# A bidirectional mLSTM and pooling block: weight loads cut into 512 KB parts paced by TensorE steps, x loads and transposes reordered

**Profile.** One profiled execution on the slowest core, in us unless ns is written; L12 is line 12 of the kernel. 1 busy time (PEld: TensorE's weight loads), 2 busy tenths in 40 slices (PEclk: granted clock), 3 DMA queues, 4 the chain that ended last, 5 costly groups with the idle time before them and its releaser, 6 DMA issues.

```text
span 852.9 us, 15697 instructions; the slowest of 8 cores (836.6 to 852.9 us)
## 1 busy us (share of the span) xinstructions
PE 685.4 (80%) x5000; PEld 417.2 (49%) x5000; DVE 422.7 (50%) x887; ACT 362.6 (43%) x662; POOL 199.0 (23%) x273
## 2 busy tenths in 40 slices
PE   0697975989487778778776698999999999999665
PEld 0364533645144434334344475666666666666532
DVE  3441422333065767646655353656555655555444
ACT  3353433555154763644634352333444443434421
POOL 6311101112012010000001023333333333333343
PEclk9998887999699999999979899999999999999978
DMA  8936794659747695383998865444534343444311
GB/s 202 157 93 124 154 183 110 104 146 142 164 144 194 181 257 138 121 239 110 226 207 166 208 131 133 147 132 103 163 114 140 126 147 121 139 131 139 118 34 74
DMA packets 114063, 124.96 MB, mean 147 GB/s; under 512 B 64752, under 2 KB 82928, under 8 KB 112960
## 3 DMA queue, kind: packets, MB, share of 16 engines
q1 hardware_dynamic: 104176, 111.08, 48.5%
q0 software_dynamic: 9808, 12.89, 10.8%
HBM read 83.18 MB, written 39.08 MB: 143 GB/s over the span
## 4 chain that ended last, share of the span: by engine, by line
PE 58%; issue 11%; DVE 11%; DMA 5%; ACT 5%; SPq 5%; POOL 3%; DVEq 1%; ACTq 0%; POOLq 0%
PE ps_mm L1464 12%; PE ps_mm L1252 9%; PE ps_mm L1421 8%; PE ps_mm L1268 6%; PE ps_mm L1409 6%; SPq L501 4%; DVE sb_cs L1137 3%; PE ps_pd L1373 3%; DMA sb_w_out<-w_out 2%; PE ps_bb L1360 2%; DMA sb_xt<-xl 2%; ACT sb_hn L974 2%; DVE sb_vaf L1080 1%; PE ps_bb L1357 1%; DVE sb_var L1084 1%
## 5 line engine op out<-in xcount | busy, mean ns | idle before, releaser
L1252 PE MATMUL ps_mm<-sb_ut,sb_w_mx 128*128 128x512 bf16 (+1 forms) x512 | 137.2, 421 | 11.1 <-DMA sb_ut<-sb_xn 5.9
L1137 DVE SCALAR_TENSOR_TENSOR sb_cs<-sb_cs,sb_gd,ps_pd 128x514 f32<-128x514 f32 x112 | 83.9, 749 | 33.4 <-PE ps_pd L1373 28.2
L922 ACT ACTIVATE sb_cb<-sb_cs,sb_gd 128x514 bf16<-128x514 f32 x120 | 85.7, 721 | 11.6 <-DVE sb_cs L1137 11.4
L1252 PEld LDWEIGHTS ps_mm<-sb_ut,sb_w_mx 128*128 128x128 bf16 x512 | 52.7, 106 | 75.0 <-issue 33.1
L867 ACT ACTIVATE sb_mxt<-ps_mm 128x512 bf16<-128x512 f32 (+1 forms) x64 | 37.7, 593 | 103.2 <-PE ps_mm L1252 102.7
L1268 PE MATMUL ps_mm<-sb_mxt,sb_cd 128*128 128x512 bf16 x320 | 79.4, 378 | 2.1 <-ACT sb_ctb L878 1.4
L684 POOL TENSOR_SCALAR sb_ssr<-sb_ssr 128x1 f32<-128x1 f32 x32 | 14.3, 448 | 240.9 <-ACT sb_junk L843 240.5
L940 ACT ACTIVATE sb_px<-ps_mm 128x512 bf16<-128x512 f32 x34 | 20.3, 597 | 105.9 <-PE ps_mm L1409 105.9
L788 POOL TENSOR_TENSOR sb_tt<-sb_tt,sb_c 128x1024 f32<-128x1024 f32 x15 | 31.9, 2127 | 141.6 <-DVE sb_tt L1177 141.6
L1464 PE MATMUL ps_mm<-sb_w_out,sb_ypt 128*128 128x512 bf16 x256 | 62.1, 386 | 2.9 <-DMA sb_w_out<-w_out 2.9
L1464 PE MATMUL ps_mm<-sb_w_out,sb_ym 128*128 128x512 bf16 x256 | 60.5, 379 | 1.6 <-POOL sb_ym L796 1.6
(11 more groups left out here) (155 smaller groups left out, 1171.7 us busy)
## 6 DMA issues: line engine op xcount, KB each, us to landing
sb_xt<-xl SPq DMA_DIRECT2D x32, 512.0 KB, 4.7
sb_oo<-xl SPq DMA_DIRECT2D x16, 512.0 KB, 6.8
out<-sb_oo SPq DMA_DIRECT2D x16, 512.0 KB, 2.9
HF_s<-sb_hf SPq DMA_DIRECT2D x14, 512.0 KB, 5.0
sb_hf<-HF_s SPq DMA_DIRECT2D x14, 512.0 KB, 7.6
VAR_s<-sb_var SPq DMA_DIRECT2D x16, 257.0 KB, 4.0
UT_s<-sb_ut SPq DMA_DIRECT2D x8, 512.0 KB, 5.1
C_s<-sb_ctb SPq DMA_DIRECT2D x4, 1024.0 KB, 7.6
```

The lines of the kernel that those rows point to most:

```text
L922: e.activation(out=k.CB[T % 2][h][:, :, :], in_=k.CS[h][:, :, :], func=AF.Copy, scale=k.GD[:, T - 16, 4 * d + h:4 * d + h + 1]).then_inc(s ...
L1137: op = e.scalar_tensor_tensor(out=k.CS[h][:, :, :], in0=k.CS[h][:, :, :], scalar=scale, in1=k.PD[:, :, 0:257], op0=ALU.mult, op1=ALU.add)
L1252: op = e.matmul(ps[:, 0:n], lhsT=k.WMX[:, kc, cc * 128:(cc + 1) * 128], rhs=k.UT[b % 2][:, kc, 2:2 + n], start=(kc == 0), stop=(kc == 7))
```

**Starting point.**

| | before |
|---|---|
| median of 3 runs (lowest, highest) | 854.51 us (854.39, 855.01) |
| the profiled execution's time | 853.94 us |
| its span, the slowest of 8 cores | 852.9 us (836.6 to 852.9) |
| TensorE matmul, busy | 685.4 us (80%) |
| VectorE, ScalarE, GpSimd, busy | 422.7, 362.6, 199.0 us |
| shares of the chain that ended last | PE 58%, issue 11%, DVE 11%, DMA 5%, ACT 5%, SyncE's queue 5%, POOL 3% |
| SyncE's line 501 (transposes of convolution tiles) in that chain | 4% |
| mean traffic | 147 GB/s |

**Reference program.**

```python
def reference(x, norm_in_g, w_in, pool_w, ..., w_out, norm_out_g):      # x: (4, 4096, 1024) float32
    u = rms_norm(x, norm_in_g[0])
    pool_x, pool_z, m_x, m_z = split(u @ w_in[0], 4)                       # w_in: 1024 x 4096
    y_pool = pool_mixer(pool_x, pool_w[0], pool_scale[0]) * silu(pool_z)   # window means 2/4/8/16 minus self, then 256x256 blocks
    c = silu(centred_depthwise_conv(m_x, conv_w, conv_b))                  # 5 taps
    q, k, v = headwise(c, w_q), headwise(c, w_k), headwise(m_x, w_v)       # 4x4 blocks
    gates = [q, k, v] @ w_gates + b_gates                                  # input gate, log_sigmoid of forget gate
    h = mlstm_chunkwise(forward) + mlstm_chunkwise(backward)               # 4 heads of 256, chunks of 128
    y_m = (norm(h) * mh_norm_w + skip_w * c) * silu(m_z)
    return rms_norm(x + concat([y_pool, y_m]) @ w_out[0], norm_out_g)      # w_out: 2048 x 1024
```

**Patch.** The transposes `ct` of blocks 0 to 3 move from the head of `b_list` to the tiles' own `kv_list`. In `x_list` a tile's load `xdma` is placed right behind the `xn` that frees its buffer, ahead of the turn of x, and `xstat` is placed one tile ahead and behind the turn, where it was two. At the start the table products `cd` and the load of the first projection's weights come later in the list. The weights `px`, `pz`, `mz` (2 MB each in eight parts) and eleven of the output weights' sixteen rows are asked for in parts of 512 KB, each behind a named TensorE step that GpSimd waits for; the other five rows (`wo2`) stand in the list behind the forward scan and wait, as before, for `pz` and `mz` of the last pair. The pool folds `pfold` all go to block 3.

```diff
 def x_list(tiles):
     out = []
     for x in tiles:
-        ahead = [("xstat", x + 2)] if x + 2 < 32 and x not in (3, 4) else []
-        if x == 5:
-            out += [(1.0, [("xstat", 5)]), (1.0, [("xstat", 6)])]
         turn = [("xT", x), ("uTd" if x % 2 else "uTa", x)] if x < N_TPE else [("xtr", x)]
-        more = [("xdma", x + 3)] if 5 <= x + 3 < 32 else []
-        out.append((1.0, [("xn", x)] + ahead))
-        out.append((1.0, turn + more + ([("utst", x // 4)] if x % 4 == 3 and x >= 15 else [])))
+        out.append((1.0, ([("xstat", 5)] if x == 5 else []) + [("xn", x)] + ([("xdma", x + 3)] if 5 <= x + 3 < 32 else [])))
+        ahead = [("xstat", x + 1)] if x + 1 < 32 and x != 4 else []
+        out.append((1.0, turn + ahead + ([("utst", x // 4)] if x % 4 == 3 and x >= 15 else [])))
     return out
+
+
+def pace(name, i):
+
+    if name == "px":
+        return ("mx", 1 + i // 4, 1 + 2 * (i % 4))
+    if name == "pz":
+        return ("mx", 3 + i // 4, 1 + 2 * (i % 4))
+    if name == "mz":
+        return ("conv", 7, i)
+    return ("U", 0, 28 + i // 4, i % 4)
+
+
+WO_ROWS = (12, 13, 14, 15, 9, 10, 11, 0, 1, 2, 3)
+
+
+def paced(steps, names):
+
+    behind = {}
+    for name, n in names:
+        for i in range(n):
+            behind.setdefault(pace(name, i), []).append(("wld", name, i))
+    return [s for st in steps for s in [st] + behind.get(st, [])]
 
 
 def a_list(b):
@@ -57,7 +77,7 @@
         out.append((1.1, [("conv", 0, 7)]))
         return out
     for cc in range(8):
-        out.append((1.7, [("mx", b, cc)] + ([("wld", "mz")] if b == 7 and cc == 7 else [])))
+        out.append((1.7, [("mx", b, cc)]))
     for cc in range(8):
         out.append((1.1, [("conv", b, cc)]))
     if b >= 4:
@@ -69,7 +89,7 @@
 
 
 def kv_list(T):
-    return [(0.5, [("vt", T, 0)]), (0.5, [("vt", T, 1), ("va1", T)] + ([("vrst", T)] if T >= 16 else []))]
+    return [(0.5, ([("ct", T)] if T < 16 else []) + [("vt", T, 0)]), (0.5, [("vt", T, 1), ("va1", T)] + ([("vrst", T)] if T >= 16 else []))]
 
 
 def scan_list(d, T, kv=()):
@@ -98,7 +118,7 @@
 
 def b_list(b):
 
-    out = [(2.0, [("ct", T) for T in range(4 * b, 4 * b + 4)] + [("gate", b), ("gb1", b)]), (3.5, [("gexp", b), ("gln", b)])]
+    out = [(2.0, ([("ct", T) for T in range(4 * b, 4 * b + 4)] if b >= 4 else []) + [("gate", b), ("gb1", b)]), (3.5, [("gexp", b), ("gln", b)])]
     if b < 4:
         out += [(2.0, [("suf", b)]), (0.8, [("gc", b), ("gz", b)]), (1.0, [("gx", b)])]
         for T in range(4 * b, 4 * b + 4):
@@ -111,8 +131,6 @@
     out += kv_list(4 * b)
     for T in range(4 * b, 4 * b + 4):
         out += scan_list(0, T, kv_list(T + 1) if T % 4 != 3 else ())
-        if b == 7 and T < 31:
-            out.append((0.0, [("wld", "out", T - 28)]))
     return out
 
 
@@ -129,7 +147,7 @@
     out += [(0.35, [("band", p + 1, 0)]), (1.75, [("pz", p + 1, 2)]), (0.35, [("band", p + 1, 1)]), (1.75, [("pz", p + 1, 3)])]
     if p == 7:
         return out + [(0.35, [("band", 8, 2)]), (0.35, [("band", 8, 3)])]
-    out += [(0.0, ([("wld", "out", 3)] if p == 14 else []) + [("ldu", p - 1)]), (0.35, [("band", p + 1, 2)]), second[0], (0.35, [("band", p + 1, 3)]), second[1]]
+    out += [(0.0, [("ldu", p - 1)]), (0.35, [("band", p + 1, 2)]), second[0], (0.35, [("band", p + 1, 3)]), second[1]]
     return out + [(1.75, [("mz", p, j)]) for j in range(4)]
 
 
@@ -150,21 +168,17 @@
     if b == 1:
         return [(1.5, [("aq", h), ("aqev", h)]) for h in range(2)] + [(0.5, [("ldpw",)])]
     if b == 2:
-        return [(1.0, [("pws", g)]) for g in range(4)] + [(1.0, [("pfold", i)]) for i in range(4)]
+        return [(1.0, [("pws", g)]) for g in range(4)]
     if b == 3:
-        return [(1.0, [("pfold", i)]) for i in range(4, 16)]
+        return [(1.0, [("pfold", i)]) for i in range(16)]
     return []
 
 
-WEIGHTS_AT = {2: [("wld", "pxT")], 4: [("wld", "pz")]}
-
-
 def order():
-    steps = [("xdma", x) for x in range(5)] + [("cd", 0), ("xstat", 0), ("cd", 1), ("xstat", 1), ("cd", 2)]
+    steps = [("xdma", x) for x in range(5)] + [("cd", 0), ("xstat", 0), ("cd", 1)]
     for x in range(5):
-        steps += [s for _, e in x_list([x]) for s in e] + {0: [("cd", 3)], 1: [("wld", "mx")], 2: [("cd", 4)]}.get(x, [])
+        steps += [s for _, e in x_list([x]) for s in e] + {0: [("cd", 2)], 1: [("cd", 3)], 2: [("wld", "mx"), ("cd", 4)]}.get(x, [])
     for b in range(8):
-        steps += WEIGHTS_AT.get(b, [])
         steps += merged(a_list(b), b_list(b - 1) if b > 0 else [], x_list([x for x in range(4 * b + 5, 4 * b + 9) if x < 32]),
                         fold_lists(b))
         if b == 7:
@@ -174,6 +188,7 @@
         bulk += bulk_list(p)
     share = sum(w for w, _ in bulk) / 16
     steps += merged(b_list(7), bulk_list(15))
+    steps = paced(steps, (("px", 8), ("pz", 8), ("mz", 8), ("out", len(WO_ROWS)))) + [("wld", "wo2")]
     steps += [("ldx", 30), ("ldx", 29)]
     for T in range(31, 15, -1):
         if T >= 17:
...
+            elif a[0] == "wo2":
+                pool.wait_ge("utst1", 80)
+                pool.after("pe", "pz", 15, 3)
+                pool.after("pe", "mz", 15, 3)
+                e.dma_start(out=k.WO[:, 4:9, :], in_=w_out_v[:, 4:9, :], max_dma_last_dim=4096).then_inc(s["c_wo"], 16)
+            else:
+                name, i = a
+                pool.after("pe", *pace(name, i))
+                if name == "px":
+                    e.dma_start(out=k.WPXT[:, i, :], in_=k.w_pxT[i * 128:(i + 1) * 128, :], max_dma_last_dim=4096).then_inc(s["c_wpxt"], 16)
+                elif name == "pz":
+                    if i == 0:
+                        e.dma_start(out=k.BND[:], in_=k.bands[:, :], max_dma_last_dim=4096).then_inc(s["c_bnd"], 16)
+                    e.dma_start(out=k.WPZ[:, i, :], in_=w_in_v[:, i, D:2 * D], max_dma_last_dim=4096).then_inc(s["c_wpz"], 16)
+                elif name == "mz":
+                    pool.after("pe", "mx", 7, 7)
+                    e.dma_start(out=k.WMZ[:, i, :], in_=w_in_v[:, i, 3 * D:4 * D], max_dma_last_dim=4096).then_inc(s["c_wmz"], 16)
+                else:
+                    row = WO_ROWS[i]
                     wait_u(pool, 31)
                     pool.after("dve", "xn", 31)
-                elif part == 2:
-                e.dma_start(out=k.WO[:, k0:k1, :], in_=w_out_v[:, k0:k1, :], max_dma_last_dim=4096).then_inc(s["c_wo"], 16)
+                    if row < 4:
+                        pool.wait_ge("utst0", 64)
+                    e.dma_start(out=k.WO[:, row, :], in_=w_out_v[:, row, :], max_dma_last_dim=4096).then_inc(s["c_wo"], 16)
```

```diff
@@ -1412,7 +1427,7 @@
         elif kind in ("pz", "mz"):
             p, j = a
             u = u_of(pe, k, p)
-            pe.wait_ge("c_w" + kind, 16)
+            pe.wait_ge("c_w" + kind, 128)
```

More of the change, by code:

```diff
@@ L671, in pool_program @@
     w_in_v = k.w_in.rearrange("(kc p) c -> p kc c", p=128)
+    w_out_v = k.w_out.rearrange("(k p) d -> p k d", p=128)
     e.dma_start(out=k.IDB[:], in_=k.ident[:, :], max_dma_last_dim=4096).then_inc(s["c_idb"], 16)
@@ L741, in pool_program @@
                 load_w_mx(pool, k, w_in_v, 3)
[L742 to L750, removed]
-            else:
-                w_out_v = k.w_out.rearrange("(k p) d -> p k d", p=128)
-                part = a[1]
-                if part == 0:
+            elif a[0] == "wo2":
[3 more added lines that the diff above has]
+                e.dma_start(out=k.WO[:, 4:9, :], in_=w_out_v[:, 4:9, :], max_dma_last_dim=4096).then_inc(s["c_wo"], 16)
+            else:
+                name, i = a
[11 more added lines that the diff above has]
+                    row = WO_ROWS[i]
@@ L1394, in pe_program @@
             dt, half = i // 2, i % 2
-            pe.wait_ge("c_wpxt", 16)
+            pe.wait_ge("c_wpxt", 128)
             pe.after("dve", "pws", 3)
@@ L1456, in pe_program @@
             p, t = T // 2, (T % 2) * 128
-            pe.wait_ge("c_wo", 64)
+            pe.wait_ge("c_wo", 16 * (len(WO_ROWS) + 1))
             pe.after("dve", "band", p, 3)
```

**Estimate beforehand.** The prediction took the bound to be a wait in each of the first blocks, TensorE's for GpSimd's suffix sums, not TensorE's work. Its sum, 26 + 9 (clock) - 9 (losses) = 26 us, gave 828 us, range 813 to 844.

**Effect.** New time over old: 1.0159, so slower.

The changed kernel is slower: 869.88 us in the median of four runs, against 854.76 us for the kernel before beside it; the ratio is 1.0159, with an interval of 1.0122 to 1.0197. One of the four, 904.56 us, is an execution in which the cores of one die ran at a lower clock and took longer; the ratios here leave such slow executions out, the medians do not. The profiled execution took 865.38 us; its slowest core has a span of 864.3 us, 11.4 us more than before.

What follows compares the result with a forecast made beforehand.

Steps and rivals of the forecast that it cites:

- state updates that wait for their later transposes: State updates waiting for convolution-tile transposes moved down to their users: a cost of 7 us set against the gain.
- a way to the other side: Transposes near the state updates still take 14 us, TensorE waits in four blocks: minus 35 plus 56, 875 us; slower 0.09.
- a table product on GpSimd ahead of the fifth statistic: At the start, the fifth statistic stands behind another table product: a cost of 2 us.
- a clock that the stalls had lowered: TensorE's clock, 0.83 in the stalled stretch and 0.97 in the next: 3 us back at each of three stalls, 9 us.
- TensorE's wait for the suffix sums: Gate chain, TensorE waiting for GpSimd: about 26 of 29.2 us to go, 3 us left as the chain's own latency.
- The output weights: First output projection: gains nothing, its weights' last five rows still waiting for the same z step of the last pair.
- the 9 us that it set against the gain: Estimated losses: 2 us at the start and 7 us where state updates wait for their later transposes.

**Why the prediction was wrong.**

The forecast was 828 us, faster by 26; the change made the kernel slower, 869.88 us against 854.76 for the kernel before beside it, with a ratio of 1.0159.

**The main cause is the new place of the convolution tiles' transposes on SyncE's queue.** They were moved down to the steps that use them, behind x loads and turns that wait for other engines, and the state update of each of blocks 0 to 3 then waited for them, 31.7 us in all. With only these transposes put back at the head of the gate steps, and all else of the change kept, the kernel took 836.36 us against 852.54 for the kernel before, a ratio of 0.9799: the place is worth 3.6%, about 31 us, which turns the gain into a loss.

**The term that was mis-sized.** The sum had 7 us for state updates that wait for their later transposes. They waited 31.7 us: 3.5, 9.2, 4.5 and 14.5 in blocks 0 to 3. The prediction looked at what the transposes held up, and not at what stands ahead of them in their new place. SyncE's queue took its steps in order; in block 3 three transposes could start only at 234.58 us, behind a load that waited for VectorE, and took 12.23 us; the fourth stood behind a turn and two stores until 251.25 and landed after 5.29 us.

The prediction had named a way to the other side: transposes that still take 14 us and make TensorE wait for all of it in four blocks, 56 us, 875 us in all. It was given too small a chance. The waits were the right place to look, but the price was near twice too high, and the reason was not the one given: the four held the queue for 7.2 to 8.2 us in blocks 0 to 2 and only in block 3 for 15.1 (before, too, only blocks 1 and 3 had them that slow), and the rest of the waits is what stood ahead of them. That 875 comes near the measured time is in part luck, since it had nothing for ScalarE's order or for block 0's clock.

**The start, second in size, was mis-sized too.** The sum had 2 us, for a table product on GpSimd ahead of the fifth statistic. That delay was there, 1.93 us, but the first projection came 7.4 us later, at 39.11 us. The greater part was ScalarE's: the sum of squares of the next x tile was put behind the emptying of the turned tile, and so waited for TensorE's turn of the tile before. With only these two exchanged and the table products left where the change had put them, the first projection began at 32.18 us, and the kernel took 857.78 us, ratio 1.0059: 1.0%, about 8.5 us. In the changed kernel's trace ScalarE stood idle for 6.93 us, emptied a turned tile from 15.10 us on for 1.02, and began the statistic right behind it, at 16.02. The Trainium skill, in "Perfetto Trace Analysis", section "Tensor Engine Instruction (MATMUL, LD_WEIGHTS)", says that ScalarE, VectorE and GpSimd take their instructions strictly in order. The trace agrees.

**The clock: right where the sum looked, and a loss where it did not.** The sum had 9 us back from a clock that the stalls had lowered. With the transposes put back and the statistic exchanged, the same number of matmuls between the gates of blocks 0 and 3 kept TensorE busy for 102.83 us where it had been 110.48, at a granted clock of 0.97 in place of 0.88: 7.7 us came back. But between the first projection and the gate of block 0 the busy time rose from 45.90 to 54.46 us, the clock falling from 0.97 to 0.85. These 8.6 us, which the sum did not have, took it back; the changed kernel lost its clock there too, at 0.83.

**What held.** TensorE's wait for the suffix sums fell from 29.2 to 2.0 us, 27 where 26 had been expected. The order of x loads and statistics is what did it, as the prediction had it. With the transposes back at the head the wait stayed at 2.0 us, and there the tile whose statistic stands ahead of the sums had been asked for before the transposes; with the weights in parts and the old order of x it was 21.9 us. One thing was not run: the new order of x with the weights whole, so that the parts add nothing to it is read from that trace and not shown by a run. With both faults mended the kernel took 827.81 us, against 852.54 for the kernel before, a ratio of 0.9697, which is 26 us of 854. So the expected gain was there, and two orders on two queues took back more than it. That the size equals the forecast's is partly luck: the 9 us that it set against the gain were for the start and the state updates, and what was lost instead was block 0's clock.

**The weights in parts, which gave the change its name, moved nothing by themselves:** 852.95 us, ratio 0.9984 (0.9951 to 1.0018). They did shorten the four transposes of a block, in block 1 from 15.22 to 6.29 us, but what waited behind them waited for the x load that followed: the wait for the suffix sums lost only 7.3 us, and TensorE's folds of the pool weights, all in block 3 now, brought a new wait of 5.6. The output weights are a detail of the same kind. The prediction had no gain there; in the changed kernel TensorE's wait for them, 2.9 us before, was gone, their last part landing after 13.8 us in place of 17.7, but with the parts alone the wait was 3.6 us. So it varies between kernels that load these weights alike, from nothing to 3.6 us in the five here, by as much as it was worth.

**What to carry to other kernels.**

A step on a queue that runs in order, as SyncE's did here, is late or early by what stands ahead of it and what that waits for: before moving one down to its user, read which waits it will then stand behind, and give it room for its full time from there. When a wait is removed by an order of several steps, ask which of the moves does it; here the order of x loads and statistics did, and the moved transposes only cost. A look-ahead is kept only if no step ahead of it on any engine waits for the tile that it looks beyond.

**What the hardware showed that was not expected.**

TensorE's clock fell in block 0 of the changed kernel, while TensorE was busy. Busy time by stretch (length, PE, PEld, DVE, ACT, POOL, granted clock, DMA share, GB/s), first the kernel before:

```profile
53.00:64.00 11.00, 11.00 (x97) 8.41 (x95) 1.88 (x4) 4.83 (x10) 1.17 (x4) 1.00 0.16 49
```

and then the kernel after:

```profile
64.00:69.00 5.00, 4.07 (x23) 3.59 (x25) 0.72 (x2) 0.98 (x3) 0.00 (x0) 0.78 0.29 108
69.00:90.00 21.00, 20.73 (x144) 13.94 (x145) 1.43 (x3) 4.77 (x9) 0.96 (x3) 0.56 0.00 1
```

Both hold the same small float32 products that fold the gate weights. Before, they ran at full clock; after, in a stretch of 21 us with 20.73 us of work, the mean was 0.56, and a projection in it took 3.41 us where one at full clock took 1.73. In the Trainium skill, "TensorE: Matmul & The Clock Gate", section "What's actually happening", the clock has two levels, 1.2 and 2.4 GHz. The trace agrees: the 0.56 is then mostly time at the lower one, and 3.41 us is about twice 1.73. From 28 us to the fall TensorE had waited for normalised x tiles three times, 11.7 us in all, against once and 4.3 us before. But with the two faults mended, two waits and 6.8 us, the clock still was 0.50 from 64 to 69 us and 0.80 from 69 to 90. With only the transposes put back it was 0.61 from 69 to 90, and with the weights in parts alone, x and the start in the old order, it was 1.00 from 39.1 to 69. So the fall does not need the new place of the transposes, and the parts alone do not bring it: it comes with the new order of x or of the start. Which step does it was not tried and stays open.

The second surprise is how much a transpose by DMA depends on what else moves: four tiles of the same size in one run took 5.28 to 15.29 us of SyncE's queue, and the two longest, 15.22 and 15.29, are the two beside a 2 MB weight load. Such a load is not the only cause: with the weights in parts alone, the four of block 7 took 14.46 us right behind a store of 1 MB and a load of 512 KB on the same queue.
